# Expert stage of a trunk layer: the later choice of a token adds the earlier one's part in its own row buffer, and expert weights become the stationary operand

**Profiler page.** The page is one execution under the profiler, slowest core; times in us unless marked ns, Lnnn a source line. Parts: engine busy times, 40 slices in busy tenths (PEclk is TensorE's granted clock), DMA queues, the critical chain, the costliest instruction groups (busy, mean ns, idle before and its releaser), DMA issues.

```text
span 746.4 us, 12254 instructions
## 1 busy us (share of the span) xinstructions
PE 663.8 (89%) x5128; PEld 444.5 (60%) x5128; DVE 371.3 (50%) x655; ACT 195.1 (26%) x381; POOL 115.2 (15%) x148
## 2 busy tenths in 40 slices
PE   3999999799999898998899999989999679899850
PEld 2777776577777557888776565565454244354420
DVE  0406999552728756677664554453121225234344
ACT  0303110347253544322331243211000003012021
POOL 1000000000000106554340000004010302201223
PEclk9999999899999999999999999989999879999985
DMA  9312122111110502000350002293899929969832
GB/s 314 90 56 60 58 70 48 52 57 56 57 29 1 177 1 84 7 4 4 115 214 1 2 8 80 72 414 75 300 343 334 400 96 369 406 254 357 313 128 84
DMA packets 33593, 104.35 MB, mean 140 GB/s; under 512 B 13872, under 2 KB 17072, under 8 KB 29184
## 3 DMA queue, kind: packets, MB, share of 16 engines
q1 hardware_dynamic: 19480, 76.85, 29.2%
q10 hardware_dynamic: 7848, 14.86, 5.4%
q0 software_dynamic: 6208, 11.82, 4.4%
HBM read 97.23 MB, written 16.51 MB: 152 GB/s over the span
## 4 chain that ended last, share of the span: by engine, by line
PE 66%; DVE 16%; DMA 11%; issue 3%; ACT 2%; POOL 1%; POOLq 0%; SPq 0%; DVEq 0%
PE ps L1761 17%; PE ps L2389 10%; PE ps L2125 8%; DVE r_unit L1084 7%; PE ps L2398 5%; DMA r_unit<-x_rows,block_tokens 4%; DMA slots_y<-mix 3%; PE ps L1962 2%; PE ps L1978 2%; DVE r_unit L1100 2%; DMA r_x<-in_xT 2%; PE ps L2367 2%; DMA r_proj<-x_rows,block_tokens 1%; PE ps L2004 1%; PE ps L2161 1%
## 5 line engine op out<-in xcount | busy, mean ns | idle before, releaser
L1761 PE MATMUL ps<-r_x 128*128 128x288 f32 x800 | 201.7, 415 | 13.1 <-DMA r_x<-in_xT 13.1
L1761 PEld LDWEIGHTS ps<-r_x 128*128 128x128 f32 x800 | 154.9, 194 | 58.0 <-issue 14.6
L2389 PE MATMUL ps<-r_unit,mix 128*128 128x512 f32 x256 | 114.8, 602 | 0.0
L2389 PEld LDWEIGHTS ps<-r_unit,mix 128*128 128x128 f32 x256 | 48.5, 195 | 54.9 <-issue 54.9
L2398 PE MATMUL ps<-r_unit,mix 128*128 128x512 f32 x128 | 57.6, 593 | 1.4 <-DVE mix L1614 1.4
L1084 DVE SCALAR_TENSOR_TENSOR r_unit<-r_unit,par 128x606 f32<-128x606 f32 x60 | 51.0, 850 | 2.1
L1625 DVE SCALAR_TENSOR_TENSOR mix<-r_proj,r_x,ps 128x256 f32<-128x256 f32 x16 | 7.7, 480 | 84.7 <-ACT r_proj L999 70.2
L787 ACT COPY r_proj<-ps 128x288 f32<-128x288 f32 x25 | 10.0, 400 | 131.8 <-PE ps L1761 131.8
L2398 PEld LDWEIGHTS ps<-r_unit,mix 128*128 128x128 f32 x128 | 24.2, 190 | 31.8 <-issue 30.1
L535 POOL MEMSET r_unit<- 128x2048 f32 x1 | 1.8, 1811 | 243.6 <-DVE r_unit L1187 243.6
L1290 DVE STREAM_TRANSPOSE r_unit<-r_unit 128x256 f32<-128x256 f32 (+1 forms) x40 | 17.3, 441 | 33.9 <-ACT r_unit L860 33.6
(11 more groups left out here) (404 smaller groups left out, 1028.1 us busy)
## 6 DMA issues: line engine op xcount, KB each, us to landing
r_unit<-in_w_gu SPq DMA_DIRECT2D x16, 2048.0 KB, 9.8
r_unit<-in_w_dn SPq DMA_DIRECT2D x16, 1024.0 KB, 10.6
r_x<-in_w_in SPq DMA_DIRECT2D x25, 512.0 KB, 3.6
slots_y<-mix ACTq DMA_DIRECT2D x16, 512.0 KB, 9.0
r_x<-in_xT SPq DMA_DIRECT2D x2, 1152.0 KB, 13.1
r_proj<-in_x_tok SPq DMA_DIRECT2D x4, 512.0 KB, 9.1
x_rows<-r_proj ACTq DMA_DIRECT2D x4, 512.0 KB, 2.6
r_unit<-in_w_out SPq DMA_DIRECT2D x3, 512.0 KB, 5.6
```

The source lines that it names most:

```text
L1761: last = mm(ps[:, 2 * (j % 2) + h, 0:HALF], wring[j % RING][:, k], xT[:, k, h * HALF:(h + 1) * HALF], start=(k == 0), stop=(k == KD - 1))
L2389: last = mm(ps[:, 2 + x], xbT[x][:, k], wgu[x][:, k], start=(k == 0), stop=(k == KD - 1))
```

**Old kernel.**

- median of 3 runs: 746.27 us (738.78 to 754.73)
- profiled execution: time, span: 748.23 us, 746.4 us
- TensorE busy: 663.8 us (89%)
- VectorE, ScalarE, GpSimd busy: 371.3, 195.1, 115.2 us
- moved by DMA: 104.35 MB
- expert stage, 514 to 716 us: TensorE busy: 183.00 of 202 us

**Computes.**

```python
def hier_moe(x, wg, bg, we, be, w_gate, w_up, w_down):
    ...
    pg = jax.nn.softmax((xt @ wg).astype(F32) + bg, axis=-1)
    gp, gi = lax.top_k(pg, 1)
    ...
    ep, ei = lax.top_k(jax.nn.softmax(le, axis=-1), TOP_K_IN_GROUP)
    wts = gp * ep / jnp.sum(ep, -1, keepdims=True)
    ...
    for e in range(N_EXPERTS):
        h = jax.nn.silu(xt @ w_gate[e]) * (xt @ w_up[e])
        y = y + combine[:, e:e + 1] * (h @ w_down[e]).astype(F32)
    ...
x = layer_norm(DN_ALPHA * x + m, lp['ln2_g'], lp['ln2_b'])
```

**Change tried.** The earlier choice of a token still stores its weighted part to its slot in DRAM, but without the token's row; the later choice gathers that part (slots by a second table from the routing), adds it and its own product to the row buffer that it gathered its input into, normalises there and scatters the rows from it. This is done an expert or two later, one expert at a time; GpSimd's group list and group gathers are gone. There are six row buffers, three weight sets, and double PSUM banks for the down product. In gate-up the weights are stationary (128x128) and the 128 tokens move, so the product comes out transposed and needs no transpose; the combine weight is applied after the down product. The first expert of each group has only partials, the last one only results. The number of filler matmuls in the routing goes from 1 and 6 to 7 and 3.

```diff
+XB, SETS = 6, 3
+PER_ALPHA = 2.0 ** -0.25
...
+def results(e):
+    return e + 1 - (e + 4) // 4
+def partials(e):
+    return e + 1 - (e + 1) // 4
+def weight_set(e):
+    return (e + 1) % SETS
...
+        sets_at = ((rU, 0), (rU, 6144), (rH, 5120))
...
+        slots_y = [nc.dram_tensor(f"slots_y{g}", (3 * CAP, D), F32, kind="Internal").ap() for g in range(EXPERTS // 4)]
...
+        yb = [carve(rG, at, D)[0] for at in (2 * D, 3 * D)]
+        pr = [pr0, carve(sel, 0, D)[0]]
...
+            for e in range(2):
+                gate_up(e, weight_set(e), ld_e)
+                down(e, weight_set(e), ld_f)
+            down(2, weight_set(2), ld_f)
             sp.wait_ge(S["o_x1"], NT)
...
+            gate_up(2, weight_set(2), ld_e)
...
+            for e in range(SETS, EXPERTS):
+                sp.wait_ge(S["x_gu"], e - 2)
+                gate_up(e, weight_set(e), ld_e)
+                sp.wait_ge(S["x_dn"], 2 * (e - 2))
+                down(e, weight_set(e), ld_f)
...
+            def rows_in(e):
+                if e == XB - 1:
+                    pool.wait_ge(S["st_state"], 64)
+                if e >= XB:
+                    if (e - XB) % 4:
+                        pool.wait_ge(st_o[(results(e - XB) - 1) % 2], 16 * ((results(e - XB) + 1) // 2))
+                    else:
+                        pool.wait_ge(S["x_t"], e - XB + 1)
+                pool.indirect_dma_start(xb[e % XB], None, x1_rows[:, :], bass.IndirectOffsetOnAxis(block_tokens[:, e:e + 1], 0),
+                                        bounds_check=T - 1, oob_is_err=False).then_inc(ld_xb[e % XB], 16)
+            def partner_in(e):
+                n, z = partials(e - 1), results(e) - 1
+                pool.wait_ge(st_w[0], 16 * ((n + 1) // 2))
+                pool.wait_ge(st_w[1], 16 * (n // 2))
+                if z >= 2:
+                    pool.wait_ge(S["y_z"], z - 1)
+                pool.indirect_dma_start(pr[z % 2], None, slots_y[e // 4][0:e % 4 * CAP, :],
+                                        bass.IndirectOffsetOnAxis(block_rows[:, e:e + 1], 0), bounds_check=e % 4 * CAP - 1, oob_is_err=False).then_inc(ld_p[z % 2], 16)
+            def result_out(e, written=None):
+                z = results(e) - 1
+                pool.wait_ge(S["y_out"], written or z + 1)
+                pool.indirect_dma_start(a["o_y"][:, :], bass.IndirectOffsetOnAxis(block_rows[:, EXPERTS + e:EXPERTS + e + 1], 0),
+                                        xb[e % XB], None, bounds_check=T - 1, oob_is_err=False).then_inc(st_o[z % 2], 16)
+            for e in range(XB):
+                rows_in(e)
             pool.wait_ge(S["vec_stage"], AFTER["r_slots"])
...
+            for e in (1, 2):
+                partner_in(e)
+            for e in range(2, EXPERTS):
+                if (e - 2) % 4:
+                    result_out(e - 2)
+                if XB <= e - 2 + XB < EXPERTS:
+                    rows_in(e - 2 + XB)
+                if (e + 1) % 4 and e + 1 < EXPERTS:
+                    partner_in(e + 1)
+            result_out(EXPERTS - 1, results(EXPERTS - 1) - 1)
+            result_out(EXPERTS - 2, results(EXPERTS - 1))
...
+            def silu_gate(e):
+                act.wait_ge(S["x_g"], e + 1)
+                if e:
+                    act.wait_ge(S["x_h"], e)
+                A(hs, ps[:, 2, 0:FF], ACT.Silu).then_inc(S["x_silu"], 1)
+            def partial(e):
+                n = partials(e) - 1
+                if n >= 2:
+                    act.wait_ge(st_w[n % 2], 16 * (n // 2))
+                for q in range(2):
+                    act.wait_ge(S["x_dn"], 2 * e + q + 1)
+                    A(yb[n % 2][:, q * 512:(q + 1) * 512], ps[:, 4 + 2 * (e % 2) + q], ACT.Copy,
+                      scale=slot_w[:, e:e + 1]).then_inc(S["x_y"], 1)
+                act.wait_ge(S["x_y"], 2 * n + 2)
+                act.dma_start(slots_y[e // 4][e % 4 * CAP:(e % 4 + 1) * CAP], yb[n % 2]).then_inc(st_w[n % 2], 16)
+            def deviation(e):
+                z = results(e) - 1
+                act.wait_ge(S["y_z"], z + 1)
+                o(A(squares, xb[e % XB], ACT.Square, bias=y_mean[:, z, 1:2], scale=1.0 / 32,
+                    accum_out=y_ssq[:, z:z + 1]))
+                A(y_ssq[:, z:z + 1], y_ssq[:, z:z + 1], ACT.Sqrt, bias=LN_EPS * PER_ALPHA ** 2).then_inc(S["y_sq"], 1)
+            turned(0)
+            for e in range(EXPERTS):
+                if e >= 2 and (e - 2) % 4:
+                    deviation(e - 2)
+                silu_gate(e)
+                if e + 1 < EXPERTS:
+                    turned(e + 1)
+                if e % 4 < 3:
+                    partial(e)
+            deviation(EXPERTS - 2)
+            A(stat[:, 50:51], ident[:, 0:1], ACT.Sqrt)
+            act.wait_ge(S["y_var"], 1)
+            A(stat[:, 21:22], stat[:, 21:22], ACT.Sqrt, bias=LN_EPS * PER_ALPHA ** 2).then_inc(S["y_sq"], 1)
...
+            def hidden(e):
+                dve.wait_ge(S["x_silu"], e + 1)
+                dve.wait_ge(S["x_gu"], e + 1)
+                TT(hTs.rearrange("p f t -> p (f t)"), hs, ps[:, 3, 0:FF], ALU.mult).then_inc(S["x_h"], 1)
+            def own_row(e):
+                x, b = xb[e % XB], 4 + 2 * (e % 2)
+                dve.wait_ge(S["x_dn"], 2 * e + 2)
+                dve.wait_ge(ld_xb[e % XB], 16 * (e // XB + 1))
+                if e % 4 < 3:
+                    dve.wait_ge(S["x_y"], 2 * partials(e))
+                o(STT(x.rearrange("p (q t) -> p q t", q=2), ps[:, b:b + 2], slot_w[:, e:e + 1], x.rearrange("p (q t) -> p q t", q=2),
+                      ALU.mult, ALU.add), S["y_own"])
+            def with_partner(e):
+                z, x = results(e) - 1, xb[e % XB]
+                dve.wait_ge(ld_p[z % 2], 16 * (z // 2 + 1))
+                o(STT(x, pr[z % 2], 1.0, x, ALU.mult, ALU.add, accum_out=y_total[:, z:z + 1]))
+                o(TT(y_mean[:, z], y_total[:, z:z + 1].to_broadcast([P, 2]), moment, ALU.mult), S["y_z"])
+            def normalised(e):
+                z = results(e) - 1
+                y = xb[e % XB]
+                dve.wait_ge(S["y_sq"], z + 1)
...
+                o(v.reciprocal(y_ssq[:, z:z + 1], y_ssq[:, z:z + 1]))
+                o(STT(y, y, y_mean[:, z, 0:1], lnp[2], ALU.add, ALU.mult))
+                o(STT(y, y, y_ssq[:, z:z + 1], lnp[3], ALU.mult, ALU.add), S["y_out"])
+            def final_result():
+                e, z = EXPERTS - 1, results(EXPERTS - 1) - 1
+                y, b = xb[e % XB], 4 + 2 * (e % 2)
+                dve.wait_ge(ld_p[z % 2], 16 * (z // 2 + 1))
+                o(STT(y, pr[z % 2], 1.0, y, ALU.mult, ALU.add))
+                for q in range(2):
+                    half = y[:, q * 512:(q + 1) * 512]
+                    dve.wait_ge(S["x_dn"], 2 * e + q + 1)
+                    o(STT(half, ps[:, b + q], slot_w[:, e:e + 1], half, ALU.mult, ALU.add), (S["y_own"] if q else None))
+                    o(v.bn_stats(bst[:, 6 * q:6 * q + 6], half))
+                o(v.bn_aggr(stat[:, 20:22], bst[:, 0:12]), S["y_var"])
+                o(STT(y, y, stat[:, 20:21], lnp[2], ALU.subtract, ALU.mult))
+                dve.wait_ge(S["y_sq"], z + 1)
+                o(v.reciprocal(stat[:, 21:22], stat[:, 21:22]))
+                o(STT(y, y, stat[:, 21:22], lnp[3], ALU.mult, ALU.add), S["y_out"])
+            turned(0)
+            for e in range(EXPERTS):
+                if e >= 2 and (e - 2) % 4:
+                    with_partner(e - 2)
+                if e and (e - 1) % 4:
+                    own_row(e - 1)
+                hidden(e)
+                if e + 1 < EXPERTS:
+                    turned(e + 1)
+                if e >= 2 and (e - 2) % 4:
+                    normalised(e - 2)
+            with_partner(EXPERTS - 2)
+            final_result()
+            normalised(EXPERTS - 2)
...
-            keep_busy(1)
+            keep_busy(7)
             for k in range(2):
                 pe.wait_ge(S["r_hot"], k + 1)
                 for i in range(NT):
                     last = mm(ps[:, 6, 256:256 + 2 * EXPERTS], hot[:, k, i], at_slot[:, k, i], start=(k == i == 0),
                               stop=(k == 1 and i == NT - 1))
             last.then_inc(S["pe_stage"], 1)
-            pe.wait_ge(S["r_group"], 2)
-            r4 = ps[:, 4, 0:NT * GROUPS].rearrange("p (i g) -> p i g", g=GROUPS)
-            for j in range(NT - 1):
-                mm(r4[:, j + 1:], ones, bc_mid(group_hit[:, j], NT - 1 - j), start=(j == 0), stop=False, skip_group_check=True)
-            mm(r4[:, 1:], earlier, group_hit[:, 1:], start=False, stop=True, skip_group_check=True)
-            last = mm(r4[:, 0:1], earlier, group_hit[:, 0:1], start=True, stop=True, skip_group_check=True)
+            pe.wait_ge(S["r_who"], 2)
+            for k in range(2):
+                for i in range(NT):
+                    last = mm(ps[:, 4, 0:2 * EXPERTS], hot[:, k, i], at_slot2[:, k, i].rearrange("p c e -> p (c e)"),
```

(129 more changed lines are left out.)

195 lines of the change are left out of this document (30 added, 165 removed).

**Estimate beforehand.** TensorE was taken to set the pace of the expert stage, interrupted by late row gathers, with a nearly idle tail behind: 746 - 17 (stalls) - 15 (tail) + 2 (start) + 5 - 4 (operands) + 4 (refill waits) = 721 us, range 707 to 739.

**Outcome.** Run time went down by 2.6%.

Over ten runs each the kernel before took 752.8 us in the median (738.78 to 760.84) and the changed kernel 724.44 us (719.71 to 729.03). The ratio is 0.974, with a 95% interval of 0.968 to 0.980. The ratio is taken over the least disturbed runs of each kernel, so it is nearer to 1 than the quotient of the medians (0.962). The profiled execution of the changed kernel took 732.3 us, longer than any of those ten; that of the kernel before took 748.23 us, shorter than its median. So the two profiles lie 15.9 us apart where the medians lie 28.4 us apart.

What follows compares the result with a forecast made beforehand.

Steps and rivals of the forecast that it cites:

- 17 of 19 us of stalls: Expert loop: row gathers no longer stand behind group gathers, so 17 of TensorE's 19 us of idle time are gained.
- GpSimd's new wait on a landed result ahead of each refill: Expert loop: GpSimd waits for each result to land before it refills a buffer; 4 us of new stalls charged.
- The tail: Behind the last expert's work: 30 us shrink to about 15, one final sum and normalisation plus one more normalisation; 15 gained.
- The late start: Routing: the table of tokens comes behind six more fillers, so the first expert starts about 2 us later.
- The operands on TensorE: Gate-up as 64 matmuls of 128 columns: 5 us charged over sixteen experts, 4 us taken back for dropped small transposes.
- The strongest way to a slower kernel: Gate-up: weight loads don't overlap, 128-column matmuls cost about 0.2 us each; gate-up 12.5 us, kernel about 800 us.

**Why the prediction was right, and where it was not.**

The forecast was 721 us (707 to 739) and faster; measured were 724.4 us in the median and a ratio of 0.974 (0.968 to 0.980). That the sum came within 4 us is partly luck. It started from 746 us, the median of three runs, where ten runs of the kernel before have a median of 752.8; and it took 25 us off, where the two profiled executions differ by 15.9 us and the medians by 28.4.

**The cause.** The kernel is faster because TensorE waits less for row gathers in the expert loop, and because what follows the last expert is one expert's normalisation and not a whole group's gathers, sums and normalisations. In the profiled executions TensorE's idle time in the loop went from 19.2 to 9.8 us and the tail from 26.5 to 16.3 us, while its busy time stayed at 186.6 and 186.5 us. That GpSimd's order makes most of the loop's stalls is shown by a run: with one row gather ahead of each group's gathers, another ahead of the group's results, and the sums an expert later, the kernel before went from 756.3 to 744.2 us and its idle time to 6.5 us, with the same transfers. The exchange of the operands carries the new schedule: with the rows stationary and the rest as changed, the kernel took 738.9 us or, with the down product one expert behind, 784.1 us. The tail was read from the traces and no run isolates it: it is 25.2 to 26.7 us in every profile with group gathers, and 16.3 us in every one of the changed kernel, of its forms with another order of GpSimd or other fillers, and of its form with rows stationary and no lag.

**The loop: right mechanism, too large.** The prediction took 17 of 19 us of stalls as gained and charged 4 for GpSimd's new wait on a landed result ahead of each refill, 13 net. The profiled execution shows 9.4 net, since that wait alone cost 8.6 us at one expert. A result landed after 15.3 us, the refill and behind it the gather of the earlier choice's part stood waiting, and the sum, the deviation and the SiLU came late one after the other. The prediction also had no term for the clock: behind the stall a down product took 6.56 us instead of 3.46, at a granted clock of 0.56. With the gather of the earlier part put ahead of the refill, the idle time fell to 0.7 us and the kernel took 719.7 us, within 0.6 us over four runs. So the wait was rightly named, and charged at about half of what it cost in the profiled execution. In the medians it is near the 4 us charged (724.4 less 719.7, not measured side by side: the kernel before had medians of 752.8 and 756.3 us in the two sets of runs).

**The tail: mis-sized.** Predicted was a stretch of 30 us behind the last expert's work shrinking to 15. The last down product still ran for 3.9 of those 30 us, so the tail was 26.5, and it became 16.3: 10.2 gained and not 15.

**The late start: right for the row gathers, not for the first gate-up.** Two us were charged because the table of tokens comes behind six more fillers. With the fillers put back to 1 and 6, the table was ready 2.0 us sooner than in the changed kernel, counted from the VectorE product that it is made of, and 0.7 to 1.5 us sooner than in five other forms with the new fillers. But the first gate-up began 3.0 us later by the same count, since it stands behind the closing fillers, which the change had cut from 6 to 3: they took 7.47 us instead of 4.51. The prediction left these three out, and also the clock, which was 0.71 in that stretch instead of 0.90. What remains of the term in the kernel's time is not shown: the first gate-up lies 3.8 us later in the profile of the changed kernel (517.9 against 514.1 us), but the profiles with the old routing alone spread from 514.1 to 526.3 us.

**The operands on TensorE: right.** Gate-up takes 7.14 us (6.87 before), an expert 11.47 (11.4), the predicted 1 us over sixteen experts. The strongest way to a slower kernel did not come: 64 matmuls of 128 columns in 7.14 us are 0.112 us each, weight load included. The Trainium skill, page "TensorE: Matmul & The Clock Gate", section "Step-by-step: what each phase is for", says that the load of the next weights is pulled ahead of matmuls in flight; the trace agrees, with 0.19 us for a weight load ahead of a matmul of 512 columns and only 0.112 us from one matmul of 128 columns to the next.

**What the prediction did not see.** It took the exchange of operands as neutral and separate. It is part of the new schedule. With stationary weights the product comes out in the form that the down product needs, so the down product can follow its own gate-up at once: the SiLU runs beside the second half of gate-up, and the product of 0.42 us beside the next expert's 0.87 us of transposes. With the rows stationary and no lag, the chain of SiLU, product, two small transposes and copy is exposed, and the kernel took 738.9 us. With the lag of one expert that the kernel before used to hide this chain, it took 784.1 us, and with stationary weights and that lag 796.7 us. In the last one TensorE waited 61 us for row gathers. Its chain alternates between a result that lands (12.2 us) and the refill of the same buffer (10.0 us): six buffers refilled only after a result has landed do not cover one expert more.

**Open.** The exchange of operands alone made the kernel before 15 us faster in the median (756.3 to 741.6; ratio 0.971 to 0.997), and together with the order no more (752.4 to 739.5). Both seem to take away the same stalls, but what the operands do to them was not found. One profile each can't tell it, as row gathers landed after 7 to 9 us in the median and after up to 19.4 us in these four kernels.

**What to carry to other kernels.**

When a buffer is refilled only after its result has landed, count the experts (or tiles) from the gather to the refill, with landing times as the trace has them under load, before adding any stage of lag: here one stage more turned 0.5 us of waits for row gathers into 46 to 68. In an in-order queue, put the transfer that is needed soonest ahead of the one that waits longest. That exchange of two lines brought the median from 724.4 to 719.7 us here and the spread from 9.3 us over ten runs to 0.6 over four. Which one is needed soonest depends on the schedule: with the lag of one expert and the rows stationary the same exchange made the kernel 18 us slower (784.1 to 801.9), as TensorE was waiting for the refills. Choose the stationary operand also by what it does to the dependent chain, not only by TensorE's time.

**What the hardware showed that was not expected.**

- A store of 512 KB by ScalarE landed after 2.75 us near the end of the kernel before, and after 8.9 us in the median of the changed kernel's stores in the loop. GpSimd's gathers of partial results landed after 2.5 to 6.1 us in the tail of the kernel before, and a row gather after up to 19.36 us beside the weight loads. For a transfer that GpSimd issues, the Trainium skill, page "DMA: Bandwidth & Descriptors", section "Anatomy of one DMA — SWDGE (gpsimd) path", fits 2.0 us plus the bytes at 436 GB/s, an estimate of 3.2 us for 512 KB. The gathers of the tail lie around it; the longest row gather in the loop took six times as long.
- After a wait of 8.6 us in the loop, TensorE's down product ran at a granted clock of 0.56 and took 6.56 us instead of 3.46. After one of 2.1 us in the routing, two tables of 20 matmuls took 4.47 and 4.45 us; in the changed kernel, behind seven fillers and without the wait, they took 2.31 and 2.40.
- The form of the changed kernel without stalls spread over 0.6 us in four runs, the kernel before over 738.8 to 762.5 us in all its runs. The stalls can't be all of that spread, since the first gate-up alone lay between 514.1 and 526.3 us in the profiled executions.
